# Two-layer hybrid encoder: the FFN's first tile on unnormalised sums, four sums at the mixer's end, and sample-token values in column strips

## The edit

Three parts.

1. For the norms that stand before an FFN with a norm in front of it (n = 1, 2, 4), the FFN's first gate/up tile is multiplied from `z * g`, split into `zx_high` and `zx_low` during the down projection (ScalarE, VectorE), with two more columns that hold `g` and `b`. Three or one of its eight steps stand ahead of the norm's matmuls with ones, the rest behind them in place of the throwaway matmuls. Afterwards VectorE takes the mean times the column of `g` off, scales by 1/std and adds the column of `b`. `first_two` now does chunks 1 and 2. ScalarE's copy of minus the mean and its rounding of one more chunk, and VectorE's subtraction for that chunk, now stand inside the norm.
2. At the mixer's end the sums are folded as in the other norms, so that four matmuls with ones are left of eight; the last projections use other PSUM banks.
3. The 484 columns for the 32 sample tokens are multiplied once per feature tile, as ordinary float32 from `hT` and the raw weights, into four strips of 32 partitions of a PSUM bank; a further matmul adds the four strips. Two weight loads now wait until those matmuls have read the raw chunks.

```diff
-TURN, ALONE = 6, 2
+TURN, ALONE = 6, 4
+EARLY = (1, 2, 4)
+EARLY_FFN, EARLY_MIX = 1, 3
+ZW = SEQ + DEC + 2
...
+                if local in (TM_AT + NRAW, TM_AT + NRAW + 1):
+                    sp.wait_ge(v_parts_ready, l + 1)
...
-                    for t in range(2):
+                    for t in (1, 2):
...
+            def stats(n):
+                first = (0 if n not in EARLY else EARLY_MIX if n % 3 == 1 else EARLY_FFN)
+                for k in range(first):
+                    early_tile(n, k)
+                mean, square = stat_banks(n)
                 pe.wait_ge(zsum_ready, n + 1)
+                pe.matmul(mean, ones, zsum[:, 0, :], start=True, stop=False, skip_group_check=True)
+                pe.wait_ge(zsqsum_ready, n + 1)
+                pe.matmul(square, ones, zsqsum[:, 0, :], start=True, stop=False, skip_group_check=True)
                 pe.wait_ge(z_ready, 5 * (n + 1))
                 pe.matmul(mean, ones, z[:, 7, :], start=False, stop=True, skip_group_check=True).then_inc(mean_ready, 1)
                 pe.wait_ge(zsq_ready, 5 * (n + 1))
                 pe.matmul(square, ones, zsq[:, 1, :], start=False, stop=True, skip_group_check=True).then_inc(stat_ready, 1)
-                if n < 3 * DEPTH - 1:
+                if n in EARLY:
+                    for k in range(first, KD):
+                        early_tile(n, k)
+                elif n < 3 * DEPTH - 1:
                     for _ in range(KEEP_CLOCK):
...
+            def early_tile(n, k):
+                c = next_chunks(n)
+                _, wh, wl = (a.rearrange("p (g k n) -> p g k n", g=2, k=KD) for a in chunk(c % LAYER_CHUNKS))
+                if k == 0:
+                    pe.wait_ge(low_ready, c + 1)
+                    pe.wait_ge(z_ready, 5 * n + 3)
+                pe.wait_ge(zx_low_ready, KD * early_before(n) + k + 1)
+                for g in range(2):
+                    mm = three(ps[:, gate_bank(0) + g, 0:ZW], wh[:, g, k, :], wl[:, g, k, :], zx_high[:, k, :], zx_low[:, k, :],
+                               k == 0, k == KD - 1)
...
-                    for b, (lo, hi) in enumerate(((0, 128), (128, 256), (256, 288))):
+                    if k == 4:
+                        sample_tokens()
+                    for b in range(2):
...
+                def sample_tokens():
+                    pe.wait_ge(h_ready, KD * event)
+                    for k in range(KD):
+                        w = chunk(TM_AT + k // 4)[0].rearrange("p (k n) -> p k n", k=4)[:, k % 4, :]
+                        rows = slice(32 * (k % 4), 32 * (k % 4) + 32)
+                        mm = pe.matmul(ps[rows, TM_BANK[2], 0:V_TOK], hT[:, k, SEQ:TOK], w, start=(k < 4), stop=(k >= 4),
+                                       skip_group_check=True)
+                    mm.then_inc(v_parts_ready, 1)
...
+                pe.wait_ge(v_parts_copied, l + 1)
+                pe.matmul(ps[0:32, TM_BANK[2], 0:V_TOK], add_four, v_parts, start=True, stop=True).then_inc(v_added, 1)
...
             def norm(n):                                       # ScalarE
                 act.wait_ge(mean_ready, n + 1)
                 act.activation(msq[:, :], stat_banks(n)[0], ACT.Square, scale=1.0 / D_MODEL).then_inc(msq_ready, 1)
+                if n in EARLY:
+                    act.activation(minus_mean[:, :], stat_banks(n)[0], ACT.Copy, scale=-1.0 / D_MODEL).then_inc(mean_copied, 1)
+                    high_until(next_chunks(n) + NSPLIT)
                 act.wait_ge(var_ready, n + 1)
...
                 center(1)                                      # VectorE
+                if n in EARLY:
+                    low_until(next_chunks(n) + NSPLIT)
                 dve.wait_ge(rstd_ready, n + 1)
                 scale(0)
...
+                def early_gate():
+                    n = 3 * l + 2 * i - 1
+                    dve.wait_ge(chunk_used, base + 1)
+                    link(dve.tensor_copy(shift[:, :, :], ps[:, gate_bank(0):gate_bank(0) + 2, TOK:ZW]))
+                    for g, out in ((0, silu_g[:, 0, :]), (1, gated[:, 0, :])):
+                        ins = dve.scalar_tensor_tensor(out=out, in0=minus_mean[:, :], scalar=shift[:, g, 0:1],
+                                                       in1=ps[:, gate_bank(0) + g, 0:TOK], op0=ALU.mult, op1=ALU.add)
+                    ins.then_inc(early_read, 1)
...
+            def early_low(n, q):
+                for j in (2 * q, 2 * q + 1):
+                    dve.wait_ge(zx_high_ready, KD * early_before(n) + j + 1)
+                    dve.scalar_tensor_tensor(out=zx_low[:, j, 0:TOK], in0=z[:, j, :], scalar=gb[:, l, which, 0, j:j + 1],
+                                             in1=zx_high[:, j, 0:TOK].bitcast(F32), op0=ALU.mult,
+                                             op1=ALU.subtract).then_inc(zx_low_ready, 1)
```

More of the change, by code:

```diff
@@ L49 @@
 NRAW, NSPLIT = 3, 3
-TURN, ALONE = 6, 2
+TURN, ALONE = 6, 4
 KEEP_CLOCK = 8
-TURNS = (GU_CHUNKS - 2 * ALONE) // TURN
-assert TURNS * TURN + 2 * ALONE == GU_CHUNKS and TURN % NRAW == 0 and TURN % NSPLIT == 0
+TURNS = (GU_CHUNKS - ALONE) // TURN
+assert TURNS * TURN + ALONE == GU_CHUNKS and TURN % NRAW == 0 and TURN % NSPLIT == 0
+EARLY = (1, 2, 4)
+EARLY_FFN, EARLY_MIX = 1, 3
+ZW = SEQ + DEC + 2
 assert LAYER_CHUNKS % NRAW == 0 and LAYER_CHUNKS % NSPLIT == 0
@@ L168, in encoder_program @@
         gated, e = sb("gated", [P, 2, TOK], offset=e)
+        zx_high, e = sb("zx_high", [P, KD, ZW], F32R, offset=e)
+        zx_low, e = sb("zx_low", [P, KD, ZW], F32R, offset=e)
+        minus_mean, e = sb("minus_mean", [P, TOK], offset=e)
+        shift, e = sb("shift", [P, 2, 2], offset=e)
         ends = [e]
@@ L299, in squares_added, with next_chunks, early_before @@
         def squares_added(n, q):
-            return 2 * n + q - (n + 1) // 3
+            return 2 * n + q
         def stat_banks(n):
-            bank = 4 if n % 3 == 1 else 2
-            return ps[:, bank, 0:TOK], ps[:, bank + 1, 0:TOK]
+            return ps[:, 2, 0:TOK], ps[:, 3, 0:TOK]
+        def next_chunks(n):
+            return (n // 3 + (n % 3 == 2)) * LAYER_CHUNKS + (MIX_AT, FFN1_AT, FFN0_AT)[n % 3]
+        def early_before(n):
+            return EARLY.index(n)
         def by_pool(c):
@@ L394, in square_sums @@
                     pool.wait_ge(zsq_ready, 5 * n + q + 1)
[L395 to L398, removed]
+                    pool.tensor_tensor(zsqsum[:, :, :], zsqsum[:, :, :], zsq[:, :, :], ALU.add).then_inc(zsq_added, 1)
                     pool.wait_ge(zsq_added, squares_added(n, q))
@@ L474, in gate_up @@
                         pe.wait_ge(low_ready, TURN * m + (l * LAYER_CHUNKS + base + t + 1))
-                    if k == 0 and f * KF + t > 2:
+                    if k == 0 and t > 3:
                         pe.wait_ge(gated_ready, TURN * m + (f * KF + t - 2))
@@ L508, in ffn @@
                         gate_up(0, k)
-                    for k in range(KD):
-                        gate_up(1, k)
+                    for t in (1, 2):
+                        for k in range(KD):
+                            gate_up(t, k)
+                    pe.wait_ge(gated_ready, 1)
                 else:
@@ L513, in ffn @@
                         first_two(k)
+                    pe.wait_ge(early_read, early_before(event - 1) + 1)
+                for k in range(KD):
+                    gate_up(3, k)
                 with pe.Fori(0, TURNS) as m:
@@ L878, in first_four, with token_weights @@
                             mm.then_inc(half_ready if j == 0 else chunk_used, 1)
+                def token_weights(k):
+                    return (a.rearrange("p (k n) -> p k n", k=4)[:, k % 4, :] for a in chunk(TM_AT + k // 4)[1:])
                 def token_major(k):
-                    _, wh, wl = (a.rearrange("p (k n) -> p k n", k=4) for a in chunk(TM_AT + k // 4))
+                    wh, wl = token_weights(k)
                     if k % 4 == 0:
                         pe.wait_ge(low_ready, l * LAYER_CHUNKS + TM_AT + k // 4 + 1)
-                    for b, (lo, hi) in enumerate(((0, 128), (128, 256), (256, 288))):
[L886 to L890, removed]
+                    if k == 4:
+                        sample_tokens()
+                    for b in range(2):
+                        out, toks = ps[:, TM_BANK[b], 0:V_TOK], slice(128 * b, 128 * b + 128)
+                        pe.matmul(out, x_high[:, k, toks], wh, start=(k == 0), stop=False, skip_group_check=True)
+                        pe.matmul(out, x_high[:, k, toks], wl, start=False, stop=False, skip_group_check=True)
+                        mm = pe.matmul(out, x_low[:, k, toks], wh, start=False, stop=(k == KD - 1), skip_group_check=True)
                     if k % 4 == 3:
                         mm.then_inc(chunk_used, 1)
+                def sample_tokens():
+                    pe.wait_ge(h_ready, KD * event)
+                    for k in range(KD):
+                        w = chunk(TM_AT + k // 4)[0].rearrange("p (k n) -> p k n", k=4)[:, k % 4, :]
```

(92 more changed lines are left out.)

73 lines of the change are left out of this document (32 added, 41 removed).

## The program it belongs to

```python
def swiglu(x, w_gate, w_up, w_down):
    return (jax.nn.silu(x @ w_gate) * (x @ w_up)) @ w_down

def encoder_layer(h, mixer, ln_g, ln_b, f_gate, f_up, f_down):
    h = layer_norm(DN_ALPHA * h + 0.5 * swiglu(h, f_gate[0], f_up[0], f_down[0]), ln_g[0], ln_b[0])
    o, state = mixer(h)      # h @ w_in, four head groups, concatenated, @ w_o
    h = layer_norm(DN_ALPHA * h + o, ln_g[1], ln_b[1])
    h = layer_norm(DN_ALPHA * h + 0.5 * swiglu(h, f_gate[1], f_up[1], f_down[1]), ln_g[2], ln_b[2])
    return h, state
```

## Baseline

| what | value |
|---|---|
| time, median of 3 (lowest to highest) | 1181.95 us (1181.73 to 1183.01) |
| profiled execution: its own time, its span | 1181.46 us, 1179.6 us |
| TensorE matmuls busy (share) | 1147.2 us (97%) |
| VectorE, ScalarE, GpSimd busy (share) | 648.8 (55%), 520.0 (44%), 103.9 us (9%) |
| chain of waits that ended last, by engine | PE 91%, DVE 5%, ACT 2% |
| mean granted clock of TensorE | 0.995 of full speed |
| end of the first mixer: last matmul of the output projection starts; first matmul on the norm's result starts | 369.21 us; 375.30 us |
| end of the second FFN: last matmul of the down projection starts; first matmul on the norm's result starts | 586.03 us; 592.39 us |
| rounding one chunk of 128x2048 (`w_high`, ScalarE), mean | 1828 ns |
| subtracting it (`w_low`, VectorE), mean over the forms | 2186 ns |

### Profiler output for the unedited kernel

How to read it: one execution, slowest core, us unless ns; L and a number is a source line. 1 busy time by engine, 2 the same in 40 slices (tenths; PEclk the granted TensorE clock), 3 DMA queues, 4 the chain that set the end, 5 groups by cost and what they waited for, 6 DMA issues and landing times.

```text
span 1179.6 us, 20683 instructions
## 1 busy us (share of the span) xinstructions
PE 1147.2 (97%) x8670; PEld 1109.1 (94%) x8670; DVE 648.8 (55%) x851; ACT 520.0 (44%) x711; POOL 103.9 (9%) x92
## 2 busy tenths in 40 slices
PE   7999999999999999999999999999999999999996
PEld 6999999889898999999999999998898989999995
DVE  5454544667766645544475454455767575554443
ACT  5334333354654543443364434335446564344332
POOL 1000000210063000000100000010103510000001
PEclk9999999999999999999999999999999999999998
DMA  8445444441433554444534544443323335444431
GB/s 335 161 161 178 143 165 159 160 145 59 138 109 109 179 178 147 173 161 161 169 124 172 175 150 164 161 168 128 128 81 134 114 105 210 151 174 157 158 114 41
DMA packets 28099, 176.95 MB, mean 150 GB/s; under 512 B 3264, under 2 KB 4352, under 8 KB 10240
## 3 DMA queue, kind: packets, MB, share of 16 engines
q1 hardware_dynamic: 26288, 170.18, 42.3%
q0 software_dynamic: 1744, 5.81, 1.4%
HBM read 171.72 MB, written 4.25 MB: 149 GB/s over the span
## 4 chain that ended last, share of the span: by engine, by line
PE 91%; DVE 5%; ACT 2%; issue 1%; DMA 1%; SPq 0%; DVEq 0%; ACTq 0%
PE ps L457 25%; PE ps L458 25%; PE ps L459 25%; PE ps L496 1%; PE ps L501 1%; PE ps L497 1%; PE ps L889 1%; PE ps L887 1%; PE ps L888 1%; ACT w_high L1056 1%; PE ps L871 1%; PE ps L876 1%; PE ps L872 1%; DMA raw<-weights 1%; DVE z L1450 1%
## 5 line engine op out<-in xcount | busy, mean ns | idle before, releaser
L457 PE MATMUL ps<-x_high,w_high 128*128 128x288 f32 x1584 | 473.2, 299 | 8.8 <-DVE x_low L1761 5.9
L1339 DVE TENSOR_TENSOR w_low<-raw,w_high 128x2048 fp32r<-128x2048 f32 (+3 forms) x152 | 332.3, 2186 | 249.9 <-ACT w_high L1056 249.8
L459 PE MATMUL ps<-x_high,w_low 128*128 128x288 f32 x1584 | 468.3, 296 | 0.0
L458 PE MATMUL ps<-x_low,w_high 128*128 128x288 f32 x1584 | 468.1, 295 | 0.0
L1056 ACT ACTIVATE w_high<-raw 128x2048 fp32r<-128x2048 f32 (+2 forms) x167 | 304.6, 1828 | 128.3 <-PE ps L459 119.0
L457 PEld LDWEIGHTS ps<-x_high,w_high 128*128 128x128 f32 x1584 | 298.8, 189 | 10.1 <-DVE x_low L1761 6.0
L458 PEld LDWEIGHTS ps<-x_low,w_high 128*128 128x128 f32 x1584 | 298.6, 189 | 0.3
L459 PEld LDWEIGHTS ps<-x_high,w_low 128*128 128x128 f32 x1584 | 298.8, 189 | 0.0
L459 PE MATMUL ps<-hid_high,w_low 128*128 128x288 f32 x704 | 208.5, 296 | 0.0
L458 PE MATMUL ps<-hid_low,w_high 128*128 128x288 f32 x704 | 208.3, 296 | 0.0
L457 PE MATMUL ps<-hid_high,w_high 128*128 128x288 f32 x704 | 207.7, 295 | 0.0
(11 more groups left out here) (289 smaller groups left out, 1026.8 us busy)
## 6 DMA issues: line engine op xcount, KB each, us to landing
raw<-weights SPq DMA_DIRECT2D x139, 1024.0 KB, 4.9
raw<-weights SPq DMA_DIRECT2D x16, 768.0 KB, 4.4
raw<-weights SPq DMA_DIRECT2D x4, 968.0 KB, 4.7
raw<-weights SPq DMA_DIRECT2D x6, 512.0 KB, 3.6
out_k<-kT POOLq DMA_DIRECT2D x2, 864.0 KB, 4.7
raw<-weights SPq DMA_DIRECT2D x2, 640.0 KB, 5.0
hT<-x_in SPq DMA_DIRECT2D x4, 288.0 KB, 5.3
out_y<-hT SPq DMA_DIRECT2D x4, 288.0 KB, 2.1
```

The lines of the kernel that those rows point to most:

```text
L457: pe.matmul(out, wh, xh, start=first, stop=False, skip_group_check=True)
L458: pe.matmul(out, wh, xl, start=False, stop=False, skip_group_check=True)
L459: return pe.matmul(out, wl, xh, start=False, stop=last, skip_group_check=True)
L1339: dve.tensor_tensor(wl, r, wh.bitcast(F32), ALU.subtract).then_inc(low_ready, 1)
```

## Timing with the edit

Change in run time: -1.2%.

The changed kernel takes 1168.22 us (median of 4 runs, 1167.82 to 1168.79) against 1181.88 us before: ratio 0.9884, 95% interval 0.9869 to 0.9898, a gain of 13.7 us. The forecast was 1164.5 us with a range of 1160 to 1174. The profiled execution has a span of 1166.2 us against 1179.6 us, at the same mean granted clock (0.995).

The account below looks back on a forecast made before the run. The prediction took TensorE, busy 97% of the span, to bound the kernel. Norms gaining 4.0 + 4.0 + 4.5 = 12.5 us and strips gaining 5.5 us made 18 us, written as 1164.5 us; range 1160.0 to 1174.0.

Parts of the forecast that it names:

- TensorE bounds the kernel and the norms are its holes: Whole kernel: TensorE busy 97% of the span; at a norm it does no weight matmul for 6.4 us.
- a tile's 6.4 us of matmuls can be moved in: At a norm: 48 matmuls of 0.13 us move into the hole, 4.4 us gained at best.
- a hole of about 8.4 us: At a norm after an FFN: the hole grows to 8.4 us, with little waiting left.
- The size given, 4.0 us: Gain taken for each of the two norms it counted as standing after an FFN: 4.0 us.
- The count of norms: Sum over the norms n = 1, 2, 4: 4.0 + 4.0 + 4.5 = 12.5 us gained.
- hence 4.5 us are gained: Mixer's end: four fewer matmuls with ones remove 2 us, probably 1 us of waiting stays; 4.5 us gained.
- the splits of `z`: VectorE's and ScalarE's splits were placed in the down projection, where both have idle time.
- The strips run side by side: 484-column matmuls: four strips at once take 1.6 us; 2.9 us gained per layer, 2.0 lost without overlap; 5.5 taken for both layers.
- The delay inside the norm: In the norm: minus mean, one rounding and VectorE's subtraction delay x_high by about 2.7 us, to about 595.
- The forecast's terms: Three norms 12.5 us and, for the strips in both layers, 5.5 us: total 18 us.

## Looking back

### Why the prediction was right, and where it was wrong

The kernel became 13.7 us faster (1181.9 to 1168.2 us) because TensorE, which bounds it, loses less at the five inner norms and has less to do in the mixers. The main cause is the early tile: with it taken out everywhere the kernel took 1175.2 us, so it is worth 7.0 of the 13.7 us (6.9 us by the holes in the traces). The strips are worth 4.4 us (1172.6 us without them), and the earlier sum 3.3 us (1178.7 us with that alone in the kernel before). The change from eight sums by TensorE to four at the mixer's end loses: TensorE's hole at a mixer's end is 8.29 us with four sums and no early tile against 7.64 us before, 1.3 us over both by the traces, as no run had this part alone. 7.0 + 4.4 + 3.3 - 1.3 = 13.4 us.

Point by point:

- *TensorE bounds the kernel and the norms are its holes; a tile's 6.4 us of matmuls can be moved in.* Right. At the second FFN's end the prediction expected a hole of about 8.4 us with almost no waiting left, and it is 8.53 us with none. The size given, 4.0 us, fits the 4.2 us gained, but partly by luck: about 3.1 us are the early tile's (without it 5.2 us are lost there instead of 2.1), and 1.2 us come from the next point.
- *A gain that the prediction missed.* The diff moves half a chunk's subtraction (1.22 us on VectorE) from before the sum over `z` to behind it. The description of the change does not name it. TensorE had waited 1.0 us for that sum in norms 0, 2 and 3 (0.99 us at the second FFN's end). The prediction took the hole's length from its two ends and did not ask for the waits inside. With this order alone put into the kernel before, it took 1178.7 us instead of 1182.0, 3.3 us less; by the traces 2.4 us lie at norms 0 and 3, where the prediction gave the change nothing. GpSimd has a part in that wait too: at the second FFN's end VectorE's addition itself took 1.04 us before, beside a GpSimd addition of 1.16 us, and 0.46 us in the changed kernel.
- *The count of norms.* The prediction summed two norms after an FFN and one mixer's end. Of norms 1, 2 and 4, two are mixer's ends (1 and 4) and one is after an FFN (2). With its own sizes the sum would have been 4.0 + 4.5 + 4.5 = 13.0 us, so this slip cost 0.5 us on paper, but it hid that most of the sum hung on the mixer's end. A second slip is of sums: 18 us off 1181.95 are 1163.95 us, and 1164.5 is written.
- *The four matmuls with ones that are saved at the mixer's end are 2 us gained, about 1 us of waiting stays, and hence 4.5 us are gained.* This is the step that failed: 1.3 us were gained there, and TensorE waits 3.3 us in that hole (1.00, 0.18, 0.87 and 1.27 us) instead of 1. The four matmuls (0.48 us each) did go, but what they had added up is now added on VectorE and GpSimd, ahead of TensorE in the same chain, and one buffer of squares less makes ScalarE wait for GpSimd. Without the early tile TensorE waits 1.02 us for the sum and 1.63 us for the sum of squares. The early tile covers part of that, 1.9 us per mixer's end, and brings VectorE and ScalarE new work in the same place. The prediction put the splits of `z` into the down projection, where both engines have idle time; at the mixer's end there is none: from `z`'s third pair to `x_high` (365.16 to 377.04 us) VectorE is busy 11.55 of 11.88 us.
- *Why that place is so tight.* GpSimd's additions hold VectorE up. With them cut to 32 of 288 columns the kernel took 1162.2 us, 6.05 us less than the changed kernel (5.2 us of it in the two holes), though VectorE's work was the same; its half-chunk subtraction fell from 2.48 to 1.38 us, one addition from 1.08 to 0.46 us, four splits from 2.51 to 1.80 us. With VectorE's two half-chunk subtractions cut to 32 columns each instead, the kernel took 1165.5 us, only 2.7 us less, and each hole was 1.0 us shorter. The first of them still lasted 1.46 us, until GpSimd's addition ended, and behind the second VectorE waited 0.80 us for the statistics. So GpSimd acts there in two ways: it stretches VectorE's work, and its own sum of squares comes late. The 1.1 us of stretch ahead of `z`'s third pair count in full; how the other 1.5 us of each hole divide between the two, no run separates. The Trainium skill, SBUF — State Buffer, section "Who interferes with whom", says that a VectorE instruction with two inputs in SBUF and a GpSimd instruction that reads SBUF exclude each other and the later one blocks. These runs agree: 1.46 us against 0.18 us for the same instruction, and VectorE's addition of `z` and a PSUM operand kept its 0.45 us (367.22 us) while GpSimd was at work (366.76 to 368.47 us).
- *The strips run side by side.* Right: sixteen entries in 1.83 us against 1.6 forecast, and 4.4 us for both layers against 5.5. The held-back weight loads cost nothing that shows.
- *The delay inside the norm, 2.7 us by one rounding and one subtraction.* Right in mechanism: at the second FFN's end the first `x_high` is finished at 590.13 us, just before the early tile ends (590.39 us), and at the mixer's end, where everything is later, TensorE waits another 1.27 us for it.

The forecast's terms add up to 18.0 us, and 13.4 us show between the two spans. The 4.6 us between them are: norm 2 +0.2, norms 0 and 3 +2.4, norms 1 and 4 -5.95 (2.55 instead of 8.5 us), the strips -0.4 (5.1 us by the traces instead of 5.5), and -0.8 at the start of the program, which the change doesn't explain.

Left open: how the 0.65 us that the four sums lose divides between the longer chain and the missing buffer of squares, which no run separates. The two engines also hold each other up there: without the early tile VectorE's addition takes 1.07 us instead of 0.46 beside a GpSimd addition, and GpSimd's last one 1.65 us instead of 0.89 beside VectorE's half-chunk subtraction.

### What to carry to other kernels

Sums taken off the engine that bounds the kernel aren't gained if they land on another engine in the same chain of waits: read who the bound engine waits for at that place, and in which order that engine does its other work. Independent work ahead of a value that the bound engine waits for can cost nearly its full length, as moving 1.22 us of it showed by giving 3.3 us over three norms. Where VectorE is busy without a pause, look at GpSimd's instructions beside it before VectorE's own: an instruction much longer than its like elsewhere is the sign. And where two chains end almost together, shortening one brings little.

### What the runs showed of the hardware that was not expected

- VectorE and GpSimd don't share but exclude each other in operations that read two SBUF tensors: 0.18 us became 1.46 us beside a GpSimd addition of 1.42 us. Cutting GpSimd's additions, about 5 us of them at each mixer's end, gave 6.05 us in all, partly because their own chain became shorter too.
- Eight ordinary float32 matmuls of 484 columns in four column strips took 1.83 us, where one of the same width alone takes 0.9 us.
- With the early tile at the second FFN's end alone, 2.6 us of TensorE's waiting at the first mixer's end (1.00 and 1.63 us, with one matmul with ones between them) were followed by 6 us at half the granted clock (0.50 to 0.52), at a cost of 1.5 us; the same kernel's second mixer's end, with the same waits, kept the full clock. That an early tile in such a hole guards against this, no run here measures by itself.
